# Halving the modulation-weight buffer of a two-layer diffusion backbone, and refilling it inside each chunk

### Which function is being tuned?

```python
for l in range(DEPTH):                       # DEPTH = 2
    mod   = jnp.split((silu_c  @ ada_w[l] + ada_b[l])[:, None, :], 6, axis=-1)
    mod_c = jnp.split( silu_cc @ ada_w[l] + ada_b[l],              6, axis=-1)
    h = modulate(rms_norm(x, mix_pre_g[l]), mod[0], mod[1])
    ...                                      # l = 0: convolution and mLSTM; l = 1: pooling and attention
    x = x + mod[2] * rms_norm(y, mix_post_g[l])
    h = modulate(rms_norm(x, ffn_pre_g[l]), mod[3], mod[4])
    x = x + mod[5] * rms_norm(conv_ffn(h, ffn_w_in[l], ffn_conv_w[l], ffn_w_out[l]), ffn_post_g[l])
    ...                                      # in layer 0 the same for the context tokens, with mod_c

def conv_ffn(h, w_in, conv_w, w_out):
    g, v = jnp.split(h @ w_in, 2, axis=-1)
    g = dwconv(g, conv_w)
    return (jax.nn.silu(g) * v) @ w_out
```

### What was edited?

The buffer `ada_w` shrinks from four parts to two. Part p of a chunk now overwrites part p-2 of the same chunk, so the third and fourth part can be requested only when DVE has used the first and the second; `ada_used` begins at 2, and the counts that others wait for fall by 2. On SP each `load_ada` of a feed-forward pair is split in two, with the two granule loads between the halves. On DVE the sums of c1 move from the beginning of the pair to the point after the convolution and the two `w_lo` granules, and use `ada_acc` as c0 does. The orders beside `out0` and `down00` change: beside `out0` c0 goes ahead of `gate_rows` and c1 behind k6; beside `down00` c0 goes behind k4 and k5. The argument that sets the size of the DMA scratch space is dropped, so its default holds; GpSimd issues no DMAs in this kernel.

```diff
-        ada_w = place("ada_w", [P, 4, 2, 512])
+        ada_w = place("ada_w", [P, 2, 2, 512])
...
-        ada_full = [sem(f"ada_full{q}") for q in range(4)]
+        ada_full = [sem("ada_full0"), sem("ada_full1")]
...
-        def load_ada(sp, seq, l, cols, i=0, per=0):
-            for part in range(4):
+        def load_ada(sp, seq, l, cols, i=0, per=0, parts=range(4)):
+            for part in parts:
                 sp.wait_ge(ada_used, 4 * seq + part + 1 + 4 * per * i)
-                sp.dma_start(ada_w[:, part], w_ada[l][:, 2 * part:2 * part + 2, bass.ds(cols * 512, 512)]
-                             ).then_inc(ada_full[part], 16)
+                sp.dma_start(ada_w[:, part % 2], w_ada[l][:, 2 * part:2 * part + 2, bass.ds(cols * 512, 512)]
+                             ).then_inc(ada_full[part % 2], 16)
...
             sp.wait_ge(gates_set, 1)
+            load_beside("out0", w_even_out, 0, (("c", 0),))
             gate_rows(0, 0, 2, 2)
-            load_beside("out0", w_even_out, 0, (("c", 0), ("c", 1), ("k", 6)))
             sp.wait_ge(gates_out, 32)
             gates_everywhere(0, gates[0], 2)
-            load_beside("out0", w_even_out, 0, (("k", 7),))
+            load_beside("out0", w_even_out, 0, (("k", 6), ("c", 1), ("k", 7)))
...
                 def up_and_chunk(g, off, j, chunk, i):
-                    load_ada(sp, chunk.seq, 1, chunk.per_cols * i + chunk.cols, i, chunk.per_seq)
+                    load_ada(sp, chunk.seq, 1, chunk.per_cols * i + chunk.cols, i, chunk.per_seq, (0, 1))
                     load_up(g, off + 1, j, i)
+                    load_ada(sp, chunk.seq, 1, chunk.per_cols * i + chunk.cols, i, chunk.per_seq, (2, 3))
...
-                            load_ada(sp, c.seq, 1, c.per_cols * i + c.cols, i, c.per_seq)
+                            load_ada(sp, c.seq, 1, c.per_cols * i + c.cols, i, c.per_seq, (0, 1))
                             if last:
                                 for k in (2 * j, 2 * j + 1):
                                     load_token(sp, name, w, first, k)
                             else:
                                 load_up(g, off + count, j)
+                            load_ada(sp, c.seq, 1, c.per_cols * i + c.cols, i, c.per_seq, (2, 3))
...
                     if name in BESIDE:
-                        load_beside(name, w, first, (("c", 0), ("k", 4), ("k", 5), ("c", 1), ("k", 6), ("k", 7)))
+                        load_beside(name, w, first, (("k", 4), ("k", 5), ("c", 0), ("k", 6), ("c", 1), ("k", 7)))
...
-            pe.wait_ge(ada_used, 4 * c.seq + 8 + 4 * c.per_seq * i)
+            pe.wait_ge(ada_used, 4 * c.seq + 6 + 4 * c.per_seq * i)
...
                 def used(k):
-                    return 4 * seq + 5 + k // 2 + 4 * c.per_seq * i
+                    return 4 * seq + 3 + k // 2 + 4 * c.per_seq * i
                 for k in range(KD):
                     if k % 2 == 0:
-                        dve.wait_ge(ada_full[k // 2], 16 * (seq + 1) + 16 * c.per_seq * i)
+                        dve.wait_ge(ada_full[k // 2 % 2], 16 * (2 * seq + k // 4 + 1) + 32 * c.per_seq * i)
...
                         if chunks:
                             dve.wait_ge(unit_done, u + 2 * i)
-                            for e in range(2):
-                                ada_sums(chunks[e], sums_of[e:], i)
+                            ada_sums(chunks[0], sums_of, i)
                         psum_read(dve, u, i)
                         ...
                         unit_low(n + 4, i)
                         u, n = u + 1, n + 2
+                        if chunks:
+                            dve.wait_ge(unit_done, u + 2 * i)
+                            ada_sums(chunks[1], sums_of, i)
                         psum_full(dve, u, i)
...
-            nc.gpsimd.memset(mark[:, 10:11], 0.0).then_inc(ada_used, 4)
+            nc.gpsimd.memset(mark[:, 10:11], 0.0).then_inc(ada_used, 2)
...
-    nc = bacc.Bacc("TRN2", target_bir_lowering=False, num_devices=1, dynamic_dma_scratch_size=8192)
+    nc = bacc.Bacc("TRN2", target_bir_lowering=False, num_devices=1)
```

More of the change, by code:

```diff
@@ L603, in _ @@
                     if not l and g == 2:
-                        sp.wait_ge(ada_used, 4 + 4 * N_SEQ)
+                        sp.wait_ge(ada_used, 2 + 4 * N_SEQ)
                         sp.wait_ge(gates_set, 2)
@@ L634, in beside_columns @@
         def beside_columns(pe, name, e):
-            pe.wait_ge(ada_used, 4 * (BESIDE[name][0] + e) + 8)
+            pe.wait_ge(ada_used, 4 * (BESIDE[name][0] + e) + 6)
             for q in range(4):
@@ L946, in ffn @@
                             for j in range(2):
-                                product(pe, u + j, n + 2 * j, h, always, segs=segs, i=i, ada=chunks[j] if chunks else None, of=sums_of[j:])
+                                product(pe, u + j, n + 2 * j, h, always, segs=segs, i=i, ada=chunks[j] if chunks else None)
                     if off + count == FFN_GROUPS[g] // 2:
@@ L1487, in used @@
                 def used(k):
-                    return 4 * seq + 5 + k // 2 + 4 * c.per_seq * i
+                    return 4 * seq + 3 + k // 2 + 4 * c.per_seq * i
                 for k in range(KD):
                     if k % 2 == 0:
-                        dve.wait_ge(ada_full[k // 2], 16 * (seq + 1) + 16 * c.per_seq * i)
+                        dve.wait_ge(ada_full[k // 2 % 2], 16 * (2 * seq + k // 4 + 1) + 32 * c.per_seq * i)
                     for e, x_ in enumerate(c.vectors):
-                        w, scale = ada_w[:, k // 2, k % 2, :], cond[:, k, x_:x_ + 1]
+                        w, scale = ada_w[:, k // 2 % 2, k % 2, :], cond[:, k, x_:x_ + 1]
                         if not k:
```

### What did one profiled run look like?

The page is one execution under the profiler, slowest core; times in us unless marked ns, Lnnn a source line. Parts: engine busy times, 40 slices in busy tenths (PEclk is TensorE's granted clock), DMA queues, the critical chain, the costliest instruction groups (busy, mean ns, idle before and its releaser), DMA issues.

```text
span 1758.7 us, 22097 instructions
## 1 busy us (share of the span) xinstructions
PE 1646.6 (94%) x8770; PEld 1379.8 (78%) x8770; DVE 1015.1 (58%) x1438; ACT 559.0 (32%) x880; POOL 65.2 (4%) x86
## 2 busy tenths in 40 slices
PE   6999998787899999999999999898899999999998
PEld 3688887575788887888888887787587878888886
DVE  2999993344574777367734445642884654344344
ACT  2313123554163231122320223631332643232233
POOL 0400000221000000000000000100000000000001
PEclk9999998698899999999999999898999999999999
DMA  9412212111512644345424132140001133233232
GB/s 293 149 45 72 72 48 84 43 55 39 153 36 91 212 151 168 108 145 202 143 84 155 49 96 60 37 147 25 24 1 49 49 96 120 73 98 117 73 99 92
DMA packets 134010, 169.45 MB, mean 96 GB/s; under 512 B 15970, under 2 KB 92450, under 8 KB 133930
## 3 DMA queue, kind: packets, MB, share of 16 engines
q1 hardware_dynamic: 133360, 168.11, 30.0%
q10 hardware_dynamic: 570, 0.22, 0.1%
HBM read 166.17 MB, written 2.15 MB: 96 GB/s over the span
## 4 chain that ended last, share of the span: by engine, by line
PE 82%; DVE 8%; ACT 4%; issue 2%; POOL 1%; DMA 1%; POOLq 0%; DVEq 0%; SPq 0%; ACTq 0%
PE acc L658 46%; PE acc L710 19%; PE acc L682 3%; PE acc L875 2%; PE acc L1048 2%; PE acc L1027 2%; PE acc L762 1%; DVE w_lo L1481 1%; PE acc L909 1%; PE acc L1002 1%; PE acc L630 1%; PE acc L853 1%; DVE x L1653 1%; DMA ada_w<-in_ada_w 1%; PE acc L888 1%
## 5 line engine op out<-in xcount | busy, mean ns | idle before, releaser
L658 PE MATMUL acc<-h_hi,w_hi 128*128 128x512 f32 (+1 forms) x1424 | 416.4, 354 | 6.8 <-DVE w_lo L1481 4.4
L658 PE MATMUL acc<-h_lo,w_hi 128*128 128x512 f32 (+1 forms) x1424 | 413.0, 351 | 0.0
L658 PE MATMUL acc<-h_hi,w_lo 128*128 128x512 f32 (+1 forms) x1424 | 412.4, 351 | 0.0
L1481 DVE TENSOR_TENSOR w_lo<-raw,w_hi 128x1024 fp32r<-128x1024 f32 x186 | 223.1, 1230 | 164.7 <-ACT w_hi L1066 164.6
L1066 ACT ACTIVATE w_hi<-raw 128x1024 fp32r<-128x1024 f32 x186 | 189.3, 1054 | 260.8 <-PE acc L710 225.0
L658 PEld LDWEIGHTS acc<-h_hi,w_hi 128*128 128x128 f32 x1424 | 230.5, 189 | 43.9 <-DVE w_lo L1481 4.8
L658 PEld LDWEIGHTS acc<-h_lo,w_hi 128*128 128x128 f32 x1424 | 231.3, 189 | 39.1
L658 PEld LDWEIGHTS acc<-h_hi,w_lo 128*128 128x128 f32 x1424 | 229.7, 188 | 38.4
L710 PE MATMUL acc<-w_hi,hid_hi 128*128 128x512 f32 x440 | 176.3, 401 | 0.0
L710 PE MATMUL acc<-w_lo,hid_hi 128*128 128x512 f32 x440 | 175.7, 399 | 0.0
L710 PE MATMUL acc<-w_hi,hid_lo 128*128 128x512 f32 x440 | 175.5, 399 | 0.0
(11 more groups left out here) (239 smaller groups left out, 2109.1 us busy)
## 6 DMA issues: line engine op xcount, KB each, us to landing
ada_w<-in_ada_w SPq DMA_DIRECT2D x88, 512.0 KB, 6.0
raw<-in_ffn_w_in SPq DMA_DIRECT2D x88, 512.0 KB, 3.6
raw<-in_ffn_w_out SPq DMA_DIRECT2D x44, 512.0 KB, 4.0
raw<-in_even_w_in SPq DMA_DIRECT2D x24, 512.0 KB, 4.5
ada<-in_ada_w SPq DMA_DIRECT2D x8, 1024.0 KB, 12.3
raw<-in_odd_w_in SPq DMA_DIRECT2D x12, 512.0 KB, 4.5
raw<-in_even_w_out SPq DMA_DIRECT2D x8, 512.0 KB, 4.6
ada_m<-in_ada_w SPq DMA_DIRECT2D x8, 512.0 KB, 4.0
```

The costliest lines, as they stand in the source:

```text
L658: last = nc.tensor.matmul(acc[:, s, m, t0:t1], w[:, slot, kk, c], x_[:, k, t0:t1], start=(k == 0 and q == 0), stop=(k == KD - 1 and q == 2))
L1481: return nc.vector.tensor_tensor(out_, in0, in1, op)
```

### How long did it take before?

| | before |
|---|---|
| median of 3 runs | 1762.59 us (1760.44 to 1763.25) |
| the profiled execution | 1760.44 us, with a span of 1758.7 us |
| TensorE busy with matmuls | 1646.6 us, 94% of the span |
| VectorE busy | 1015.1 us, 58% |
| ScalarE busy | 559.0 us, 32% |
| mean granted TensorE clock | 0.966 |
| loads of `ada_w` | 88 of 512 KB, median 6.0 us from issue to landing |

### Did it help?

New time over old: 1.0333, so slower.

The changed kernel takes 1820.69 us (median of 4 runs, 1816.74 to 1822.86) and the kernel before 1761.51 (4 runs, 1760.01 to 1763.25): a ratio of 1.0333, 95% interval 1.0311 to 1.0355. It is slower, and 1.7 us from the forecast of 1819. The profiled execution has a span of 1820.0 us, 61.3 more than before, at a mean granted clock of 0.952 (0.966 before).

The account below looks back on a forecast made before the run. TensorE, busy for 94% of the span, was taken to bound the kernel. Terms 28 + 21 + 1.5 + 8.5 - 3 + 1 = 57 us on 1760.4 gave 1817.4, stated as 1819 on the median; range 1800 to 1840.

Parts of the forecast that it names:

- The refill in the open: In each pair, parts 2 and 3 land 5.6 us after request, waited for uncovered; a chunk takes 9.9 us, not 6.0.
- The first rival: Refills land in 3.6 us, c1 is 1.5 us late eight times, the clock holds: about 1778 us; chance 0.11.
- c1, eight stalls of 3.5 us, 28: At V's end in eight pairs, TensorE waits 3.5 us for c1's late sums: 28 us (13 to 38).
- The clock, seven times 3.0 us, 21: Behind seven of the c1 stalls, a stretch at 1.2 GHz costs 3.0 us each: 21 us (12 to 28).
- c0, 1.5 us once: At the end of U, c0's sums come late only in the first pair of FIRST: 1.5 us.
- `down00`, +8.5: At `down00`, c0 requested behind k4 and k5 delays the columns, with slow clock: +8.5 us (5 to 11).
- `out0`, -3: At `out0`, c0 ahead of the gate rows gives back 11 us, c1 then stalls 5.3: gain 3 (0 to 8).
- The start, +1: At the start, `EVEN` is refilled too, mostly covered by sums and DVE's idle time: 1 us (0 to 3.5).

Follow-up runs that it names:

- second experiment: Kernel before, four-part buffer and its load orders kept, only c1's sums moved behind the convolution and two `w_lo` granules: 1760.72 us, ratio 0.9991.
- the fifth: Changed kernel, parts 2 and 3 requested ahead of the granule loads, c1's parts 0 and 1 summed ahead of the `w_lo` granules: 1796.02 us.
- the sixth: Changed kernel, refills placed under other work, `down00`'s old order, c0 and half of c1 ahead of the gate rows at `out0`: 1773.26 us.
- fourth experiment: Changed kernel with parts 2 and 3 of each feed-forward chunk requested ahead of the two granule loads: 1822.82 us, ratio 1.0347.
- the fillers: Changed kernel plus unread matmuls: 28 ahead of c1's columns, 1817.32 us; with 18 more ahead of c0's in FIRST and THIRD, 1824.04 us.
- eighth experiment: Changed kernel with 28 unread matmuls of 240 columns at the end of each V, ahead of c1's columns: 1817.32 us, ratio 1.0297.
- seventh experiment: Changed kernel with `down00`'s old order restored, c0 loaded ahead of k4 and k5: 1813.42 us, ratio 1.0269.
- first experiment: Kernel before, all four buffer parts kept, c0 and c1 requested ahead of the gate rows at `out0`: 1748.39 us, ratio 0.9921.

### Why was the prediction right, and where it was not?

**The refill in the open: right.** 5.6 us from c1's part-0 row; measured 5.2 to 5.5 for parts 2 and 3 in the last pair, 5.49 on the chain, and 4.8 to 7.3 for c1's refill over the eight pairs. The second experiment shows that the move costs nothing, the fifth that cover takes 27 us of the loss away, and the sixth, with `out0` and `down00` reordered as well, 47. The first rival, with landings of 3.6, met its landing in the fourth experiment and still not its time, since only part 2 landed so soon. The Trainium skill, "DMA: Bandwidth & Descriptors", "Anatomy of one DMA", puts a DMA on the GpSimd path at about 2.0 us plus its bytes at 436 GB/s, an estimate of 3.2 us for 512 KB. The loads here are issued by SyncE, so the prediction compared two paths; the trace comes near the figure for a load with nothing ahead of it (3.5 in the fourth experiment) and is 2.0 to 2.3 above it beside granules.

**c1, eight stalls of 3.5 us, 28: the count right, the size low.** By TensorE's timeline they are 3.22, 4.26, 3.98, 5.15, 3.83, 4.11, 3.70 and 3.10: 31.4 in all, 3.9 each. The longest, in SECOND, goes with a landing of 7.31. The last THIRD pair shows where the difference lies: c1's sums start 10.7 us after V's start where the working had 880.1 - 869.67 = 10.4, and take 10.0 against 9.9.

**The clock, seven times 3.0 us, 21: right as an account, wrong as a cause.** The rows give it almost exactly. Five stalls are followed by a U: these took 19.38, 18.69, 19.23, 18.3 and 19.04 us, 9.3 over 5 x 17.06, and the columns ahead of them 5.1 over 5 x 0.79. Two are followed by long runs of products: 1.6 us in `down01` (69.15 against 67.58) and 3.1 behind FOURTH (L660, 69.78 against 66.67), with 2.2 for their columns. That is 21.3.

But the sum treated it as a cost on top of the stalls, and the fillers speak against that: with the clock over the THIRD pairs at 0.99 instead of 0.91, the time stays nearly where it was (1817.3 and 1824.0 against 1820.7). They are not a clean test, as filler takes time of its own at the end of U or V; DVE's row gives the reason. A pair is no longer set by TensorE's products.

From the end of one c1's sums to the end of the next DVE needs, by its timeline above: 10.5 to c0's start at 906.53 (a wait for V's columns and ScalarE, the product with `hid`, `hid_lo`, two granules), 10.1 for c0 with its hole, 4.0 until `gpad` is there, 7.8 for the convolution and two granules, 10.0 for c1 with its hole: 42.4. Without the two holes, 42.4 - 8.2 = 34.2, just under TensorE's own 35.4. So a pair that follows a pair costs 8.2 of refill less 1.2 of margin, 7.0 us, as an estimate (7.15 by the periods).

Little of that is clock. In this loop stand only c1's columns, 1.87 at the low clock where they took 1.05 with filler, and the 0.4 us by which the slow U (to 917.01) outlasts c0's sums (to 916.66): 1.2 of the 3.0 us that the sum charged, and the fillers did not bring even these back as a whole. The rest of the slow U filled time in which TensorE would have waited for c0, as it does in the eighth experiment. The prediction had seen one half of this ("this also gives c0 the 1 to 3 us it needs") and did not draw the consequence. That its 3.5 + 3.0 = 6.5 us for a stall and its clock come near the 7.15 of a pair is in part luck: the 3.0 was picked from 1.7 to 4.0 for a cause that sets little of it. Its first rival, 1778 with the clock kept, was by the same working wrong in its mechanism and not only in its landings: with a 5.5 us landing, a clock that is kept does not shorten the pair by its 3 us.

**c0, 1.5 us once: about right.** 0.22 in the first pair and 0.62 in one more, 0.8 together, since the slow U covers it elsewhere.

**`down00`, +8.5: mis-sized, +10.2.** From V's columns to the second half it was 711.92 - 668.27 = 43.7 and is 737.48 - 683.68 = 53.8. Part 0 of c0 took 7.25 us where the working had 5.6, behind two granules; that is most of the difference, and the 72 matmuls behind the wait ran 1.1 us longer than before (19.64 against 18.51) where 0.5 had been taken. Part 3 landed in 3.63 (3.8 taken). The seventh experiment puts 7 of the 10 on the order.

**`out0`, -3: right, -2.5.** c0 is in time. c1 is late by 15.3 - 9.3 = 6.0 us (5.3 expected) behind `g_rows`, 11.62 us, and the columns end at 477.7 (478 expected). The first experiment measured the 11 that were on offer.

**The start, +1: nothing.** The stretch under the convolution products is 0.3 us shorter than before; DVE's idle 1.83 us took the refills up.

**The sum.** 31.4 + 21.3 + 0.8 + 10.2 - 2.5 + 0 = 61.2 against the span's 61.3; predicted 57. It came out because it is an account of what TensorE's row shows, and that adds up whatever the causes are. By causes, from the milestones: the eight pairs cost 50 (three in FIRST 18.2, SECOND and THIRD 27.7, FOURTH 4.2: a pair that opens a group costs less, since no refilled pair runs ahead of it), `down00` 10.2, the slow clock in the products behind `THIRD` and `FOURTH` 4.7, `out0` -2.8, layer 1 -0.8. Of the slow clock only these 4.7 and what lies in `out0` and `down00` stand outside the loop that DVE sets. The scratch argument has no term of its own here; layer 1, which the edit leaves alone, gives no sign that it costs anything (-0.8).

### What carries over to other kernels?

A buffer that holds half a chunk is not double-buffering when a part is worth 1.5 us of arithmetic and a load 5.6: count how much of other work stands between the release of a buffer and its next use, and place that work there. Test two margins together, as each change alone may be free or cheap (0 and 27 us here) while both cost 59. And before charging a slow clock, ask which engine sets the loop: work at 1.2 GHz that fills time in which TensorE would wait anyway costs nothing, and filler that held the clock bought nothing here that can be told from noise.

### What did the runs show of the hardware beyond what was expected?

- How soon a 512 KB load lands depends on what is under way around it. In the fourth experiment one with nothing ahead of it landed in 3.5 us, and the next, issued 1.5 us behind it and with two more of the same size right behind, in 5.3, about as much as one with two ahead of it (5.2 to 5.5). At `down00` in the changed kernel one issued 2.8 us behind another, with nothing following, landed in 3.6. That the loads behind count is likely from this, but no run separates them from the one ahead. The Trainium skill, "Trainium Kernel Development and Optimization", "Key Constraints", says that transfers of all queues run on the same 16 DMA engines and interleave. The loads here share one queue; their times are in keeping with interleaving.
- An idle time of TensorE of 1.6 us was once followed by 1.2 GHz, and a longer one was not: in the eighth experiment V took 18.60 us behind an idle time of 1.64, while behind one of 1.73, at 908.26, the granted clock stayed at 1.00. So the length of the wait alone did not decide.
- Two DMAs that write the gate rows element by element (`g_rows`, 4 KB each) took up to 11.6 us to land, and the 512 KB load issued behind them 13.53. Moving them behind the large loads was worth 14 us in the first experiment, 11.4 of them by the rows of that stage; it is the only kernel here that is clearly below the kernel before.
